# Two of four channel chunks of a depthwise convolution move from VectorE to GpSimd

## The chip, the cores and the metric

The kernel runs on one core of a Trainium2 chip. The metric is the device time of one execution in microseconds (us); the time given is the median of several runs.

## What is computed

A first block (RMS norm, a projection to 2560 columns, a conformer convolution beside a neighbourhood attention of 8 heads, an output projection, a gated feed-forward layer) and then two layers of a second kind (norm, projections, sparse attention, a convolution of 3 taps, gates, a feed-forward layer). All is float32, for 256 positions of width 1024. The change touches only the convolution of the first block:

```python
def conformer_conv(a, gate, dw_kernel, dw_bias, ln_g, ln_b):
    u = a * jax.nn.sigmoid(gate)                      # (1, 256, 512)
    pad = CONV_WIDTH // 2                             # CONV_WIDTH = 31
    y = lax.conv_general_dilated(u, dw_kernel[:, None, :], window_strides=(1,),
        padding=[(pad, pad)], dimension_numbers=("NWC", "WIO", "NWC"),
        feature_group_count=u.shape[-1])
    y = y + dw_bias
    y = layer_norm(y, ln_g, ln_b)                     # over the 512 channels
    return jax.nn.silu(y)
```

Its result is joined with that of the attention and goes through the output projection.

## The kernel before

Five engines run their own instruction lists and wait for each other on semaphores. Float32 matrix products are made of three passes: each weight unit (128 x 2048 numbers, 256 columns of a matrix) arrives in `raw` by a DMA of SyncE's queue (L359), ScalarE rounds it to `whi` (L744), VectorE computes the rest `wlo = raw - whi` (L1014, called "split" here), and TensorE multiplies hi by hi, hi by lo and lo by hi (L428 to L430). There are 6 buffers for raw units and 3 for split ones.

In the first block the projection has 10 units j = 0 to 9 (`A_OUT`). Channels lie on the partitions. Units 0 to 3 give the convolution's gate and value: `cu`, 4 chunks of 128 channels by 256 positions with a rim of zeros; VectorE writes chunks 0 and 1 of it at j = 2 and chunks 2 and 3 at j = 4 (L1128). Units 4 to 9 give q, k and v. At j = 6 and j = 8 VectorE normalises q and k (L1135 to L1139), and TensorE transposes them (L510). Ahead of its work at j, VectorE splits unit j + 2.

The convolution is 31 taps for each of 4 chunks, 124 instructions of 128x256 on VectorE: tap 0 is a TENSOR_SCALAR (L1101), each other one a SCALAR_TENSOR_TENSOR that multiplies a shifted view of `cu` with a column of `kcol` and adds to `y` (L1104). They come out of a generator, `conv_taps`, in the order chunks 0 and 1 for all taps, then chunks 2 and 3, each waiting for the one before the last. The list `TAPS_AT` says how many are issued at each j, `TAPS_AT_HEAD` how many in each of heads 0 to 5; head 6 issues all that are left.

The attention then runs head by head: TensorE makes the scores (L521, L524), VectorE adds the bias and takes the maximum (L1069, negated in L1073), ScalarE takes the exponential (L786), VectorE the reciprocal of the sum (L1147), then come the convolution's taps of this head; ScalarE normalises (L865), TensorE transposes (L535) and multiplies with v (L546). In each head TensorE also runs 5 matmuls on zeros (L481). In head 7 TensorE waits for all taps and takes the mean over the channels (L579), then VectorE subtracts it (L1156), ScalarE squares, TensorE takes the variance (L591), VectorE and ScalarE finish the LayerNorm and the gate, and the output projection starts.

GpSimd sets up constants in the first 4 us and is then idle until the rotary embedding of the second kind of layer, near 391 us; there it later also does the short convolution of that layer (L1350 to L1359), while VectorE splits units. `cB` is a buffer of 128x1024 which the first block does not use; ScalarE writes it at units 12 and 13 of each later layer.

Of the kernel before, what the change touches and what calls it, by code (L numbers as in the profile page):

```python
# [18 lines left out]
ALU = mybir.AluOpType  # L19
# [3 lines left out]
P = 128  # L23
D = 1024
T = 256
# [4 lines left out]
KA = DA // P  # L30
GRID_W, NA_ROWS, NA_COLS = 64, 8, 16
GRID_ROWS = T // GRID_W
TAPS = 31
# [40 lines left out]
LAYER_LINKS = 76  # L74
POOL_LINKS = 23

TAPS_AT = (0, 0, 8, 6, 8, 8, 6, 8, 6, 8)
TAPS_AT_HEAD = 8
DVE_TAPS = KA * TAPS


WARM_START, WARM_HEAD = 10, 5
# [42 lines left out]
def build(nc, d):  # L125
# [12 lines left out]
    with ExitStack() as ctx:  # L138
        def sb(name, shape, dt=F32):
            return ctx.enter_context(nc.sbuf_tensor(name, shape, dt))  # L140

        def sem(name):
            return ctx.enter_context(nc.semaphore(name))
# [18 lines left out]
        cu = sb("cu", [P, KA, T + 2 * PAD])  # L162
        y = sb("y", [P, KA, T])
        cB = sb("cB", [P, KA, T])
# [5 lines left out]
        kcol = sb("kcol", [P, TAPS * KA])  # L170
# [56 lines left out]
        par_sb = sem("par_sb")  # L227
# [24 lines left out]
        o_ps = sem("o_ps")  # L252
        o_hi = sem("o_hi")
        o_lo = sem("o_lo")
        conv_dve = sem("conv_dve")
        rden_ok = sem("rden_ok")
        ln_mu = sem("ln_mu")
# [46 lines left out]
        def a_unit(j, turns=0):  # L304
            return Unit(j, turns)
# [120 lines left out]
        def _(pe):  # L426
# [52 lines left out]
            def keep_warm(n, bank=col[0]):  # L479
                for _ in range(n):  # L480
                    pe.matmul(bank[:], zeros[:, 0:P], zeros[:], start=True, stop=True)  # L481
# [31 lines left out]
            def scores(a, h):  # L513
                pe.wait_ge(qk_T, 4 * a + 4)
                if h >= 2:
                    pe.wait_ge(s_max, HEADS * a + h - 1)
                off = DH * (h % 2)
                for t in range(NT):
                    out = S_BANK[h % 2][:, t * T:t * T + keys(a, t)]
                    windowed = isinstance(a, int)  # L520
                    mm = pe.matmul(out, qT[off:off + DH, h // 2, t * P:t * P + P], kT[off:off + DH, h // 2, 0:keys(a, t)],  # L521
                                   start=True, stop=not windowed)
                    if windowed:
                        mm = pe.matmul(out, ident16[:], wmask[:].rearrange("p r c -> p (r c)"), start=False, stop=True)  # L524
                mm.then_inc(s_ps, 1)

            def turn_probs(a, h):
                pe.wait_ge(p_ok, HEADS * a + h + 1)
                if h >= 1:
                    pe.wait_ge(p_T, HEADS * a + h)  # L530
                for kt in range(NT):
                    for t in range(NT):
                        if kt * P >= keys(a, t):
                            continue
                        tr = pe.transpose(T_BANK[:, kt * T + t * P:kt * T + t * P + P],  # L535
                                          expo[h % 2][:, t, kt * P:kt * P + P], ident[:])
                tr.then_inc(p_ps, 1)
# [20 lines left out]
            for j in range(A_OUT):  # L558
# [9 lines left out]
                if j == 7 or j == 8:  # L568
                    n = j - 7
                    pe.wait_ge(qk_tok, n + 1)  # L570
                    turn((qtok, ktok)[n], n)
            for h in range(HEADS):
                if h + 1 < HEADS:
                    scores(0, h + 1)
                else:

                    pe.wait_ge(conv_dve, DVE_TAPS)
                    for c in range(KA):
                        mm = pe.matmul(MU[:, 0:T], ones[:], y[:, c, :], start=c == 0, stop=c == KA - 1)  # L579
                    mm.then_inc(ln_mu, 1)  # L580
                keep_warm(WARM_HEAD, col[3])
                turn_probs(0, h)
                if h == 1:
                    pe.wait_ge(evac, A_OUT)
                if h >= 1:
                    values(0, h - 1)
# [420 lines left out]
        def _(dve):  # L1007
# [3 lines left out]
            def split(u, size=UNIT):  # L1011

                dve.wait_ge(w_hi, u.upto())
                dve.tensor_tensor(wlo[:, u.buf, 0:size], raw[:, u.slot, 0:size], whi[:, u.buf, 0:size].bitcast(F32),  # L1014
                                  ALU.subtract).then_inc(w_lo, 1)
# [75 lines left out]
            def conv_taps():  # L1091

                n = 0
                for chunks in ((0, 1), (2, 3)):
                    for w in range(TAPS):
                        for c in chunks:
                            if w:
                                dve.wait_ge(conv_dve, n - 1)
                            tap = kcol[:, w * KA + c:w * KA + c + 1]
                            if w == 0:  # L1100
                                ins = dve.tensor_scalar(y[:, c, :], cu[:, c, 0:T], tap,  # L1101
                                                        gcol[:, G_DWB + c:G_DWB + c + 1], ALU.mult, ALU.add)
                            else:
                                ins = dve.scalar_tensor_tensor(y[:, c, :], cu[:, c, w:w + T], tap, y[:, c, :],  # L1104
                                                               ALU.mult, ALU.add)
                            ins.then_inc(conv_dve, 1)
                            n += 1
                            yield c
# [13 lines left out]
            for j in range(A_OUT):  # L1122
# [8 lines left out]
                if j in (6, 8):  # L1131
                    n = (j - 6) // 2
# [8 lines left out]
                    split(a_unit(j + 2))  # L1141
                convolve(TAPS_AT[j])
            dve.wait_ge(bias_in, 16 * GRID_ROWS * GRID_ROWS)
            softmax_max(0, 0)
            for h in range(HEADS):
                dve.wait_ge(s_exp, NT * (h + 1))
                dve.reciprocal(rden[:, h % 2, :], den[:, h % 2, :]).then_inc(rden_ok, 1)  # L1147
                convolve(TAPS_AT_HEAD if h < HEADS - 2 else 4 * TAPS)
                if h + 1 < HEADS:
# [69 lines left out]
            with chain.loop(LAYERS, LAYER_LINKS) as l:  # L1219
# [6 lines left out]
                for j in range(L_CONV):  # L1226
# [12 lines left out]
                    if j == 5:  # L1239
                        for h in range(IDX_HEADS):  # L1240
                            dve.wait_ge(lgt_sb, IDX_HEADS * l + h + 1)
                            for t in range(NT):
                                n = P * (t + 1)
# [70 lines left out]
        @block.gpsimd  # L1314
        def _(pool):
            chain = Chain(pool, pool_chain)
            link = chain.link
            tmp = [rtmp[:, 0:2, :].rearrange("p a b -> p (a b)"), rtmp[:, 2:4, :].rearrange("p a b -> p (a b)")]
            link(pool.memset(ident[:], 0.0))
            pool.affine_select(out=ident[:], in_=ident[:], compare_op=ALU.not_equal, fill=1.0, base=0,  # L1320
                               pattern=[[-1, P]], channel_multiplier=1).then_inc(consts, 1)


            link(pool.memset(wmask[:], 0.0))
            n, half = GRID_W - NA_COLS, NA_COLS // 2
            for i, p0 in enumerate((0, GRID_W)):
                v = wmask[p0:p0 + GRID_W, :, :]

                pool.affine_select(out=v[:, :, 0:n], in_=v[:, :, 0:n], compare_op=ALU.is_ge, fill=OUTSIDE, base=half,
                                   pattern=[[0, GRID_ROWS], [1, n]], channel_multiplier=-1).then_inc(wmask_ok, 1)  # L1330
                pool.wait_ge(wmask_ok, 2 * i + 1)

                pool.affine_select(out=v[:, :, NA_COLS:GRID_W], in_=v[:, :, NA_COLS:GRID_W], compare_op=ALU.is_ge,
                                   fill=OUTSIDE, base=half - 1 - NA_COLS, pattern=[[0, GRID_ROWS], [-1, n]],
                                   channel_multiplier=1).then_inc(wmask_ok, 1)
                pool.wait_ge(wmask_ok, 2 * i + 2)
            pool.wait_ge(consts, 4)
            pool.tensor_copy(ident16[:], ident[:]).then_inc(wmask_ok, 1)


            pool.wait_ge(rope_in, 16)
            with chain.loop(LAYERS, POOL_LINKS) as l:
                n0 = A_OUT + L_CONV * l
                for n, tok in enumerate((qtok, ktok)):
                    pool.wait_ge(evac, n0 + 4 + 2 * n)
                    rotate(pool, link, tok[:].rearrange("p t (h d) -> p t h d", d=DH), HEADS, rtmp).then_inc(rope_tok, 1)
                    pool.wait_ge(rope_tok, 2 * l + n + 1)
                pool.wait_ge(lg_ok, l + 1)
                pool.wait_ge(evac, n0 + 12)
                link(pool.tensor_tensor(cu[:, :, CONV_K - 1:CONV_K - 1 + T], cC, cH, ALU.mult))  # L1350
                for w in range(CONV_K):
                    for c in range(KA):
                        tap = lg[:, LG_CONV + w * KA + c:LG_CONV + w * KA + c + 1]
                        out = y[:, c, :] if w == 0 else tmp[c % 2]
                        link(pool.tensor_tensor(out, cu[:, c, w:w + T], tap.broadcast_to([P, T]), ALU.mult))
                        if w:
                            link(pool.tensor_tensor(y[:, c, :], y[:, c, :], out, ALU.add))
                pool.wait_ge(evac, n0 + 14)
                pool.tensor_tensor(y[:], y[:], cB[:], ALU.mult).then_inc(c_ok, 1)  # L1359
# [42 lines left out]
```

## Time and profile before

| | |
|---|---|
| median of 3 runs | 1146.89 us (1146.83 to 1147.53) |
| the profiled execution | 1147.53 us, span in the trace 1145.5 us |
| TensorE matmul / weight load busy | 1094.4 us (96%) / 988.9 us (86%) |
| VectorE busy | 676.6 us (59%) |
| ScalarE busy | 548.8 us (48%) |
| GpSimd busy | 73.3 us (6%), 80 instructions |
| granted TensorE clock, mean | 0.982 of full speed |

Times in the trace are microseconds from the start of the span. The busy time of an engine is the union of its instructions' spans; a span is longer than the pace of such instructions in a row, as one starts before the last has ended.

### The profile page before, as it was taken

Reading aid. Unit: us, or ns where it says so; the run is one execution under the profiler, and the core shown is the slowest. Engines: PE = TensorE matmul, PEld = TensorE weight load, DVE = VectorE, ACT = ScalarE, POOL = GpSimd, SP = SyncE. Lnnn points to the kernel's source line nnn. Section 1 sums busy time; section 2 is a strip of 40 time slices with the busy share of each in tenths; the row PEclk is TensorE's granted clock in tenths of the full one; section 3 lists DMA queues with packets and bytes.
Section 4 is the critical chain, followed back from the end, with each engine's and each line's share of the span. In section 5 each row is a group of like instructions: output and inputs, shape, how many; then the busy total and the mean of one; then the engine's idle time right before and its main releaser. Section 6 shows DMA issues by size and latency. Waiting matters only on the chain.

```text
span 1145.5 us, 19040 instructions
## 1 busy us (share of the span) xinstructions
PE 1094.4 (96%) x7450; PEld 988.9 (86%) x7450; DVE 676.6 (59%) x1033; ACT 548.8 (48%) x718; POOL 73.3 (6%) x80
## 2 busy tenths in 40 slices
PE   6878799999998999999999999989999999999996
PEld 5875379999997999889799989879998988999995
DVE  5498866554455576647664555475665476555554
ACT  6254465434336444536554444464455555444442
POOL 0000000000000115300000000003080000000000
PEclk7989899999999999999999999999999999999998
DMA  7882034645634746227466564555532383656520
GB/s 220 226 289 73 1 111 148 220 162 168 220 110 157 221 148 184 75 75 259 146 210 193 183 183 156 184 163 170 173 122 74 123 300 105 210 181 191 176 90 37
DMA packets 149085, 184.38 MB, mean 161 GB/s; under 512 B 17358, under 2 KB 134304, under 8 KB 149024
## 3 DMA queue, kind: packets, MB, share of 16 engines
q1 hardware_dynamic: 148808, 183.43, 50.4%
q8 instruction: 41, 0.67, 0.2%
q14 instruction: 20, 0.16, 0.0%
q10 hardware_dynamic: 216, 0.11, 0.0%
HBM read 182.48 MB, written 1.97 MB: 161 GB/s over the span
## 4 chain that ended last, share of the span: by engine, by line
PE 82%; DVE 8%; SPq 3%; ACT 3%; issue 2%; DMA 1%; ACTq 0%; DVEq 0%
PE col L428 18%; PE col L430 17%; PE col L429 17%; PE acc L428 8%; PE acc L429 8%; PE acc L430 8%; DVE y L1104 4%; DVE wlo L1014 2%; SPq L381 1%; PE acc L546 1%; SPq L374 1%; PE acc L521 1%; ACT uhi L765 1%; SPq L359 1%; DVE ulo L1044 1%
## 5 line engine op out<-in xcount | busy, mean ns | idle before, releaser
L1014 DVE TENSOR_TENSOR wlo<-raw,whi 128x2048 fp32r<-128x2048 f32 (+1 forms) x179 | 390.5, 2186 | 189.6 <-ACT whi L744 187.1
L428 PE MATMUL col<-uhi,whi 128*128 128x256 f32 (+1 forms) x1392 | 398.5, 286 | 8.1 <-DVE ulo L1044 8.1
L430 PE MATMUL col<-uhi,wlo 128*128 128x256 f32 (+1 forms) x1392 | 395.7, 284 | 0.0
L429 PE MATMUL col<-ulo,whi 128*128 128x256 f32 (+1 forms) x1392 | 395.6, 284 | 0.0
L744 ACT ACTIVATE whi<-raw 128x2048 fp32r<-128x2048 f32 (+1 forms) x179 | 325.4, 1821 | 103.7 <-PE acc L430 76.7
L428 PEld LDWEIGHTS col<-uhi,whi 128*128 128x128 f32 (+1 forms) x1392 | 268.1, 193 | 14.2 <-issue 7.9
L429 PEld LDWEIGHTS col<-ulo,whi 128*128 128x128 f32 (+1 forms) x1392 | 268.2, 193 | 1.5
L430 PEld LDWEIGHTS col<-uhi,wlo 128*128 128x128 f32 (+1 forms) x1392 | 268.0, 193 | 0.0
L428 PE MATMUL acc<-whi,mhi 128*128 128x512 f32 x376 | 147.1, 391 | 0.6 <-DVE wlo L1014 0.6
L429 PE MATMUL acc<-wlo,mhi 128*128 128x512 f32 x376 | 146.8, 390 | 0.0
L430 PE MATMUL acc<-whi,mlo 128*128 128x512 f32 x376 | 146.3, 389 | 0.0
L428 PE MATMUL col<-whi,uhi 128*128 128x256 f32 x320 | 93.3, 292 | 6.3 <-DVE wlo L1014 6.3
L429 PE MATMUL col<-wlo,uhi 128*128 128x256 f32 x320 | 91.8, 287 | 0.0
L430 PE MATMUL col<-whi,ulo 128*128 128x256 f32 x320 | 91.7, 286 | 0.0
L430 PEld LDWEIGHTS acc<-whi,mlo 128*128 128x128 f32 x376 | 70.6, 188 | 15.1
L428 PEld LDWEIGHTS acc<-whi,mhi 128*128 128x128 f32 x376 | 70.7, 188 | 14.6 <-DVE wlo L1014 1.0
L429 PEld LDWEIGHTS acc<-wlo,mhi 128*128 128x128 f32 x376 | 70.8, 188 | 13.0
L990 ACT ACTIVATE xn<-col 128x512 f32<-128x512 f32 x32 | 19.1, 598 | 117.8 <-PE col L430 117.8
L428 PEld LDWEIGHTS col<-whi,uhi 128*128 128x128 f32 x320 | 62.8, 196 | 7.6 <-DVE wlo L1014 7.0
L429 PEld LDWEIGHTS col<-wlo,uhi 128*128 128x128 f32 x320 | 62.8, 196 | 0.0
L430 PEld LDWEIGHTS col<-whi,ulo 128*128 128x128 f32 x320 | 62.6, 196 | 0.0
L905 ACT ACTIVATE mhi<-xn 128x512 fp32r<-128x512 f32 x43 | 27.2, 632 | 73.7 <-DVE xn L1189 47.5
(194 smaller groups left out, 1089.7 us busy)
## 6 DMA issues: line engine op xcount, KB each, us to landing
raw<-in_w_in SPq DMA_DIRECT2D x52, 1024.0 KB, 5.8
raw<-in_w_mlp_up SPq DMA_DIRECT2D x32, 1024.0 KB, 5.7
raw<-in_w_mlp_down SPq DMA_DIRECT2D x32, 1024.0 KB, 4.9
raw<-in_w_gate SPq DMA_DIRECT2D x11, 1024.0 KB, 5.4
raw<-in_w_up SPq DMA_DIRECT2D x11, 1024.0 KB, 5.6
raw<-in_w_down SPq DMA_DIRECT2D x11, 1024.0 KB, 4.8
raw<-in_w_mix_out SPq DMA_DIRECT2D x8, 1024.0 KB, 6.0
raw<-in_w_out SPq DMA_DIRECT2D x4, 1024.0 KB, 12.3
```

What stands on the lines that cost most here:

```text
L359: sp.dma_start(dst, src).then_inc(landed[u.slot], 16)
L374: sp.dma_start(d["skew"][h], skew).then_inc(skew_in, 16)
L381: sp.dma_start(dst, d["skew"][:, r0 + r, :, :].rearrange("h q c -> q h c")).then_inc(bias_in, 16)
L428: pe.matmul(out, l_hi, r_hi, start=start, stop=False)
L429: pe.matmul(out, l_hi, r_lo, start=False, stop=False)
L430: return pe.matmul(out, l_lo, r_hi, start=False, stop=stop)
L521: mm = pe.matmul(out, qT[off:off + DH, h // 2, t * P:t * P + P], kT[off:off + DH, h // 2, 0:keys(a, t)], start=True, stop=not windowed)
L744: act.activation(whi[:, u.buf, 0:size], raw[:, u.slot, 0:size], ACT.Copy).then_inc(w_hi, 1)
L905: act.activation(mid(mhi, s), h.rearrange("p (c t) -> p c t", c=2), ACT.Copy).then_inc(ff_hi, 1)
L990: act.activation(mlp_h[s], col[s][:], ACT.Relu).then_inc(ff_act, 1)
L1014: dve.tensor_tensor(wlo[:, u.buf, 0:size], raw[:, u.slot, 0:size], whi[:, u.buf, 0:size].bitcast(F32), ALU.subtract).then_inc(w_lo, 1)
L1104: ins = dve.scalar_tensor_tensor(y[:, c, :], cu[:, c, w:w + T], tap, y[:, c, :], ALU.mult, ALU.add)
```

## The change

Of chunks 0 and 1, VectorE computes taps 0 to 3; taps 4 to 30 are done by GpSimd, two chunks in one instruction: 27 products of a shifted view of `cu` with the tap's column, broadcast along the positions, into two halves of `cB` by turns, and 27 sums into `y`. Each product is issued ahead of the sum of the tap before it. GpSimd starts when VectorE has issued and finished its 8 instructions on chunks 0 and 1 (`conv_dve`) and the parameters are there. VectorE does all of chunks 2 and 3, in other portions. TensorE waits at L579 for VectorE's 70 instructions and for GpSimd's 27 sums. The third range of the generator, from 4 + 27 to 31, is empty.

```diff
-TAPS_AT = (0, 0, 8, 6, 8, 8, 6, 8, 6, 8)
-TAPS_AT_HEAD = 8
-DVE_TAPS = KA * TAPS
+FIRST_TAPS, GP_SUMS = 4, 27
+TAPS_AT = (0, 0, 8, 0, 8, 8, 0, 1, 8, 4)
+TAPS_AT_HEAD = 4
+DVE_TAPS = KA * TAPS - 2 * GP_SUMS
...
+        conv_prod = sem("conv_prod")
+        conv_pool = sem("conv_pool")
...
                     pe.wait_ge(conv_dve, DVE_TAPS)
+                    pe.wait_ge(conv_pool, GP_SUMS)
...
-                for chunks in ((0, 1), (2, 3)):
-                    for w in range(TAPS):
+                for w0, w1, chunks in ((0, FIRST_TAPS, (0, 1)), (0, TAPS, (2, 3)), (FIRST_TAPS + GP_SUMS, TAPS, (0, 1))):
+                    for w in range(w0, w1):
                         for c in chunks:
-                            if w:
+                            if w == w0 and w:
+                                dve.wait_ge(conv_pool, GP_SUMS)
+                            elif w > w0:
                                 dve.wait_ge(conv_dve, n - 1)
...
+            prod = [cB[:, 0:2, :], cB[:, 2:4, :]]
+
+            def product(n):
+                w = FIRST_TAPS + n
+                tap = kcol[:, w * KA:w * KA + 2].unsqueeze(2).broadcast_to([P, 2, T])
+                pool.tensor_tensor(prod[n % 2], cu[:, 0:2, w:w + T], tap, ALU.mult).then_inc(conv_prod, 1)
+
+            pool.wait_ge(conv_dve, 2 * FIRST_TAPS)
+            pool.wait_ge(par_sb, 3)
+            product(0)
+            for n in range(GP_SUMS):
+                if n:
+                    pool.wait_ge(conv_pool, n)
+                if n + 1 < GP_SUMS:
+                    product(n + 1)
+                pool.wait_ge(conv_prod, n + 1)
+                pool.tensor_tensor(y[:, 0:2, :], y[:, 0:2, :], prod[n % 2], ALU.add).then_inc(conv_pool, 1)
```

## Rows read from the trace of the kernel before

**Rows 1.** Busy time by stretch: last six projection units; the heads.

```profile
core 0: us, PE busy (x) PEld busy (x) DVE busy (x) ACT busy (x) POOL busy (x), PEclk, DMA share, GB/s
56.70:94.20 37.50, 30.37 (x214) 29.25 (x214) 36.61 (x59) 19.28 (x20) 0.00 (x0) 0.86 0.78 268
94.20:136.50 42.30, 32.73 (x131) 15.41 (x129) 33.84 (x120) 19.16 (x52) 0.00 (x0) 0.92 0.04 13
```

**Rows 2.** Waits of TensorE, 30 to 170 us: total us, times, longest.

```profile
PE col L428 <- DVE wlo L1014: 4.8, 1, 4.8
PE acc L510 <- DVE ktok L1139: 4.8, 1, 4.8
PE col L579 <- DVE y L1104: 2.8, 1, 2.8
```

**Rows 3.** Timeline of VectorE before the heads: start, duration, instructions [idle before].

```profile
43.86 2.29 DVE L1014 TENSOR_TENSOR wlo<-raw,whi 128x2048 fp32r<-128x2048 f32 x1
...
56.73 2.29 DVE L1014 TENSOR_TENSOR wlo<-raw,whi 128x2048 fp32r<-128x2048 f32 x1 [8.21 <-ACT whi L744]
...
59.66 3.26 DVE L1104 SCALAR_TENSOR_TENSOR y<-cu,kcol,y 128x256 f32<-128x256 f32 x8
...
68.21 1.21 DVE L1135 TENSOR_REDUCE ss<-xn 128x16 f32<-128x1024 f32 x1
...
70.08 1.23 DVE L1139 TENSOR_TENSOR qtok<-qtok,rn 128x1024 f32<-128x1024 f32 x1
...
94.15 0.42 DVE L1069 CUSTOM_DVE_ANT_0 xn<-acc,big 128x256 f32<-128x256 f32 x1
```

**Rows 4.** Timeline of VectorE in the heads.

```profile
106.98 3.24 DVE L1104 SCALAR_TENSOR_TENSOR y<-cu,kcol,y 128x256 f32<-128x256 f32 x8
...
112.36 3.23 DVE L1104 SCALAR_TENSOR_TENSOR y<-cu,kcol,y 128x256 f32<-128x256 f32 x8
...
129.34 7.20 DVE L1104 SCALAR_TENSOR_TENSOR y<-cu,kcol,y 128x256 f32<-128x256 f32 x18
136.46 0.42 DVE L1069 CUSTOM_DVE_ANT_0 xn<-acc,big 128x256 f32<-128x256 f32 x1
```

**Rows 5.** Timeline of TensorE in one head.

```profile
109.80 0.70 PE L521 MATMUL acc<-kT,qT 64*128 64x256 f32 x2
...
111.38 1.24 PE L481 MATMUL col<-zeros 128*128 128x512 bf16 x5
113.85 0.66 PE L535 MATMUL acc<-ident,xn 128*128 128x128 f32 x4 [1.22 <-ACT xn L865]
116.97 1.05 PE L546 MATMUL acc<-prob,vtok 128*64 128x256 f32 x4 [2.47 <-DVE mlo L1088]
```

**Rows 6.** Timeline of GpSimd in the second block's convolution.

```profile
441.58 2.42 POOL L1350 TENSOR_TENSOR cu<-qtok,ktok 128x1024 f32<-128x1024 f32 x1 [31.48 <-ACT ktok L806]
444.08 2.54 POOL L1355 TENSOR_TENSOR y<-cu,lg 128x256 f32<-128x256 f32 x1
...
448.84 0.61 POOL L1355 TENSOR_TENSOR rtmp<-cu,lg 128x256 f32<-128x256 f32 x1
449.53 2.67 POOL L1357 TENSOR_TENSOR y<-y,rtmp 128x256 f32<-128x256 f32 x1
...
452.97 0.73 POOL L1357 TENSOR_TENSOR y<-y,rtmp 128x256 f32<-128x256 f32 x1
...
466.83 2.37 POOL L1359 TENSOR_TENSOR y<-y,cB 128x1024 f32<-128x1024 f32 x1 [0.16 <-POOL y L1357]
```

**Rows 7.** Timeline of VectorE over the same stretch.

```profile
443.34 2.81 DVE L1014 TENSOR_TENSOR wlo<-raw,whi 128x2048 fp32r<-128x2048 f32 x1 [1.49 <-ACT whi L744]
446.07 0.83 DVE L1259 TENSOR_SCALAR wk<-wk 128x512 f32<-128x512 f32 x1
...
449.09 2.50 DVE L1014 TENSOR_TENSOR wlo<-raw,whi 128x2048 fp32r<-128x2048 f32 x1 [2.19 <-ACT whi L744]
...
467.36 0.42 DVE L1069 CUSTOM_DVE_ANT_0 xn<-acc,wk 128x256 f32<-128x256 f32 x1
...
467.82 1.41 DVE L1073 TENSOR_SCALAR nmx<-mx 128x2 f32<-128x2 f32 x1
```

## The prediction

> **What bounds the kernel now.** I read the table by stretches first, because the page's shares are averages and the change touches only the first block's convolution. In the stretch of the last six projection units VectorE is busy for 36.6 of 37.5 us and TensorE for 30.4 [rows 1]: VectorE is the bound there. In the stretch of the eight heads neither is full (33.8 and 32.7 of 42.3 us), GpSimd does nothing at all in either, and the DMA share is 0.04 in the second, so nothing is prefetched there that a shorter or longer stretch would help or hurt. The waits of TensorE say the same: 4.8 us for a weight split and 4.8 us for the normalised K in the first stretch, and 2.8 us at L579 for the last tap before the mean of the LayerNorm [rows 2]. Then the timeline of VectorE, for the marks the sum runs on: after the split at 43.86 VectorE has only taps left until unit 6 lands and is split at 56.73; the first softmax maximum starts at 94.15 [rows 3]. From there the heads go at a fixed pitch, tap groups start at 106.98 and 112.36, so 5.38 us a head, and the last 18 taps (from 129.34) end in the maximum of head 7 at 136.46 [rows 4]. What follows (mean, variance, gate, output projection) is one chain that the change does not touch, and after it TensorE is the bound to the end. So I forecast the time at which head 7's maximum, and with it L579, can start (136.5 now), and carry the difference to the end one to one.
>
> **What the change removes.** 54 of VectorE's 124 tap instructions. The last 18 take 129.34 to 136.46 [rows 4], 0.396 us each, so 21.4 us of VectorE time leave. By place: between the split at 56.73 and the first maximum it now does 8+8+0+1+8+4 = 29 taps instead of 44, 15 fewer, 5.9 us. Per head 4 instead of 8: a pitch of VectorE of 5.38 - 4 x 0.396 = 3.80 us. After head 6 it does 70 - 37 - 24 = 9 taps instead of 18. The last 6 (6 + 15 + 24 + 9 = 54) are those behind the split at 43.86, and they were hidden: VectorE idles 8.21 us after them [rows 3].
>
> How far can the heads follow? TensorE's own work for one head, read without its waits, is 1.58 us of scores (109.80 to 111.38), 1.2 of warming matmuls, 0.6 of transposes and 1.05 of values [rows 5]: 4.4 us. So the pitch of a head falls to 4.4, not to 3.8; seven of them are 30.8 us.
>
> **What it adds: 54 GpSimd instructions** of 128x512, 27 products and 27 sums, from the moment the 8 first taps are done (43.9; GpSimd waits on the taps and on the parameters, and queued behind that wait is only the rotary work at 391 us, far away). No row shows a 128x512 GpSimd instruction, so I bound it. A product of 128x256 takes 0.61 us, one of 128x1024 2.42 [rows 6], a straight line, 1.21 for 512. A 128x256 sum takes 0.73 [rows 6]; doubled 1.46, by the slope of the products 1.21; I take 1.3. With the 0.08 us between dependent instructions that the same rows show, now and then hidden since the product doesn't wait for the sum in front of it, one instruction costs 1.27 us and all of them 68.6 us (bounds 65 and 76). GpSimd alone would be done at 43.9 + 68.6 = 112.5, well before 136.5. The question is whether it is alone.
>
> **It is not: it and VectorE block each other.** The rows that decide are in the second block, where GpSimd already does a convolution beside the splits. GpSimd's product at 444.08 takes 2.54 us where its twin takes 0.61, its sum at 449.53 takes 2.67 where 0.73 is normal [rows 6]. VectorE ran splits from 443.34 and 449.09: GpSimd finished 0.5 to 0.6 us after them, that is, it stood still for the whole split. It also goes the other way: those two splits take 2.81 and 2.50 us instead of 2.29, and both began while a GpSimd instruction was running (441.58 + 2.42, 448.84 + 0.61); and the negation at 467.82, of only 128x2 elements, takes 1.41 us and ends with the GpSimd instruction of 466.83 to 469.20 [rows 6, 7]. The maximum at 467.36, under the same GpSimd instruction, takes its normal 0.42 us [rows 7]: it reads one operand from PSUM and one from SBUF. So what collides is a split (two SBUF tensors in) and a SBUF-to-SBUF tensor_scalar. A tap reads two SBUF tensors, cu and y, like a split. I count it as colliding.
>
> The Trainium skill, page "SBUF — State Buffer", section "Who interferes with whom", goes further than these rows: a VectorE instruction with two SBUF inputs contends with any GpSimd instruction that reads SBUF, whoever is second waits for the whole of the other, and a shared pair of ports is the reason. The rows agree for splits (2.54 and 2.67 us); for taps no run here shows it yet. By the rule the sum is the one below, 1178; by the rows of splits alone it would be the rival at 1141.
>
> Who gets the turn when both always want it? The split of 443.34 was followed at once by the tensor_scalar at 446.07, which took 0.83 us [rows 7], while GpSimd's waiting product ended at 446.62, so it had run from 446.01: GpSimd got in between two VectorE instructions queued back to back. So I let them alternate, one for one. One turn of GpSimd costs VectorE 1.15 us (the mean 1.25 less 0.1, since the split held up at 443.34 went ahead some 0.1 before the span of GpSimd's instruction closed).
>
> **The sum.** GpSimd's first product stands until the split of 43.86 is through, 46.0. To 56.7 it has the port alone: 8 instructions. From 56.73 VectorE's work to the first maximum is 37.4 - 5.9 = 31.5 us; in it are 6 splits, one product for cu, 2 normalisations like that at 70.08 and 29 taps, 38 colliding instructions. 38 x 1.15 = 43.7 us. The first maximum comes at 56.7 + 31.5 + 43.7 = 131.9 instead of 94.15. TensorE, with 30 us of work in 75, does not limit this. GpSimd has done 8 + 38 + some 3 in gaps such as the reduction at 68.21 (1.21 us, one tensor in) [rows 3], 49; the last 5 fall on head 0, whose 4 taps wait one turn each: 4.6 less the 0.6 us by which TensorE's pitch exceeds VectorE's, 4.0. Then seven heads 30.8, and the 9 taps after head 6, 5 more than the pitch holds: 2.0 less 0.6, 1.4. Maximum of head 7 at 131.9 + 4.0 + 30.8 + 1.4 = 168.1, against 136.5: +31.6 us. The profiled execution took 1147.5 us, 0.6 above the median; 1147.5 + 31.6 = 1179.1 on its scale, 1178.5 on that of the median. I say **1178**.
>
> The two new waits. L579's wait for 27 sums: behind it are queued the mean, head 7's transposes and the last values, and VectorE's subtraction waits for the mean; in this sum GpSimd is done near 138 and the wait costs nothing. If that cover goes, it is the first rival. The wait inside the tap generator is never issued: its range (4 + 27 to 31) is empty. The scratch for the products is cB, which is first written over at unit 12 of the second block, at no cost. TensorE idles more before the heads, and the clock granted there is 0.86 already [rows 1]; if the heads begin at the 1.2 GHz level, the first one or two are up to 4 us longer; I take nothing and keep it in the range.
>
> **Rivals.** *VectorE keeps the turn.* Chains of taps overlap one another, so the port may not come free until a chain ends; then VectorE is hardly delayed and GpSimd is what comes last. The time follows from the port alone: 46.0 + GpSimd 68.6 + VectorE's colliding work after 46.0 (6 splits 13.2, 62 taps 24.6, the rest 3) = 155.4, when L579 could start, 18.9 us later than now: 1166. For it: the overlap of the taps; against it: the turn at 446.01. It is also about the floor for any course in which taps and GpSimd exclude each other; with the lower bound of 65 us it is 1162.
>
> *Taps don't collide, splits do* (the other side, faster). First maximum: 94.15 - 5.9 + some 9 waits of 0.6 = 93.7; seven heads and the longer last one, 126. GpSimd: 46.0 + 68.6 + 16 (6 splits, cu, 2 normalisations) = 130.6. L579 starts at the later one, 5.9 earlier than now: 1141 (with GpSimd's lower bound 1137). The sign turns where VectorE's colliding work after 46.0 falls under 136.5 - 46.0 - 68.6 = 21.9 us; with the taps it is 41, without them 16. Only the taps' other opcode speaks for it, their two SBUF tensors speak against it.
>
> *No collision of weight in this part at all.* First maximum at 88.3, seven heads to 120: 16 us gained, 1131. The waits of [rows 6, 7] speak against it.
>
> **Chances.** Alternation (1170 to 1190) 0.62; VectorE keeps the turn, or something between (1160 to 1170) 0.23; only splits collide 0.09; no collision 0.01; a mixture that lands near zero 0.02, and 0.03 for slower beyond 1190. The range 1160 to 1190 reaches over the first two; its lower end is the floor just worked out, its upper one the sum with GpSimd's sum at 1.46 us (43 turns, half of them 0.16 longer, 3.4), the cold heads (4) and a GpSimd that keeps its turn over product and sum (3). Runs of the kernel before lie within 0.7 us, so 0.2%, 2.3 us, is about what can be told from no change. Faster 0.10, same 0.02, slower 0.88.
>
> **What the profile after would show.** A mean span of L1104 well above 1 us while GpSimd works, where 8 in a row now take 3.24; GpSimd's 128x512 instructions of 1.2 to 1.5 us where alone and longer by a tap's 0.3 to 0.4, or by a split's 2, where not; the first maximum near 132; a head pitch near 4.4 once GpSimd is done; GpSimd's last sum near 138, and L579 waiting for VectorE or nobody. If L579 waits for GpSimd and the first maximum is near 95, the first rival holds. If 8 taps still take 3.2 us while GpSimd works, taps don't collide and the forecast is wrong in sign. A GpSimd instruction of 128x512 far below 1.2 us would take most of the loss away.

## The result and the profile after

The changed kernel takes 1163.78 us (median of 4 runs, 1162.89 to 1164.91), the kernel before 1146.86 in the same session: a ratio of 1.0155, interval 1.0133 to 1.0178, some 17 us slower. Twelve further runs of the changed kernel lie between 1162.2 and 1169.7 us; the median of all 16 is 1163.7. The direction was forecast and the time lies in the range, but the forecast of +31.6 us was nearly double.

Line numbers have moved: a split is now L1018, a tap L1110 (tap 0 L1107), the maximum L1073, the mean L583, GpSimd's product L1352 and its sum L1363. First the busy times of the two stretches that answer to [rows 1], the columns as there (the first is now 64.1 us long instead of 37.5):

```profile
57.50:121.60 64.10, 37.85 (x225) 34.32 (x225) 63.20 (x42) 19.27 (x21) 62.53 (x41) 0.74 0.47 161
121.60:153.50 31.90, 28.21 (x115) 14.34 (x116) 23.25 (x86) 18.96 (x52) 4.80 (x4) 0.83 0.00 1
```

VectorE and GpSimd are both "busy" for nearly the whole first stretch, 63.2 and 62.5 of 64.1 us. That is the trap of this profile: VectorE has 15 taps less there than before and shows 27 us more, since the span of an instruction contains its waiting for the other engine. TensorE's waits in the changed kernel (total us, times, longest), which answer to [rows 2]:

```profile
PE col L431 <- DVE wlo L1018: 16.1, 3, 7.7
PE acc L538 <- ACT xn L869: 13.4, 1, 13.4
PE acc L513 <- DVE qtok L1145: 5.1, 1, 5.1
```

Its waits for splits grew from 4.8 to 16.1 us, and it stands 13.4 us before the first transposed head. The wait for taps or for GpSimd's sums at L583 is not in the list at all. Now VectorE's timeline, against [rows 3] and [rows 4]:

```profile
57.55 2.87 DVE L1018 TENSOR_TENSOR wlo<-raw,whi 128x2048 fp32r<-128x2048 f32 x1 [11.82 <-ACT whi L748]
...
75.27 10.48 DVE L1110 SCALAR_TENSOR_TENSOR y<-cu,kcol,y 128x256 f32<-128x256 f32 x8
85.67 1.21 DVE L1141 TENSOR_REDUCE ss<-xn 128x16 f32<-128x1024 f32 x1
...
121.61 0.41 DVE L1073 CUSTOM_DVE_ANT_0 xn<-acc,big 128x256 f32<-128x256 f32 x1
...
129.78 1.65 DVE L1110 SCALAR_TENSOR_TENSOR y<-cu,kcol,y 128x256 f32<-128x256 f32 x4
131.35 0.42 DVE L1073 CUSTOM_DVE_ANT_0 xn<-acc,big 128x256 f32<-128x256 f32 x1
...
139.28 0.42 DVE L1073 CUSTOM_DVE_ANT_0 xn<-acc,big 128x256 f32<-128x256 f32 x1 [0.26 <-issue]
...
153.48 0.42 DVE L1073 CUSTOM_DVE_ANT_0 xn<-acc,big 128x256 f32<-128x256 f32 x1
```

Eight taps take 10.4 us (75.27 to 85.67), 1.30 each, instead of 3.2. The reduction right behind them, one tensor in, keeps its 1.21 us while GpSimd goes on. Four taps at 129.78, when GpSimd is done, take their normal 1.65. The first maximum comes at 121.6 instead of 94.2, head 7's at 153.5 instead of 136.5: 17.0 us, which is also the difference of the two spans (1162.5 - 1145.5). In this pair of traces nothing is lost or won behind it. GpSimd's timeline in the same kernel, alone, beside taps, and at its end:

```profile
53.66 1.04 POOL L1352 TENSOR_TENSOR cB<-cu,kcol 128x512 f32<-128x512 f32 x1
54.66 1.26 POOL L1363 TENSOR_TENSOR y<-y,cB 128x512 f32<-128x512 f32 x1
56.00 1.04 POOL L1352 TENSOR_TENSOR cB<-cu,kcol 128x512 f32<-128x512 f32 x1
...
78.80 1.46 POOL L1363 TENSOR_TENSOR y<-y,cB 128x512 f32<-128x512 f32 x1
80.34 1.11 POOL L1352 TENSOR_TENSOR cB<-cu,kcol 128x512 f32<-128x512 f32 x1
81.41 1.47 POOL L1363 TENSOR_TENSOR y<-y,cB 128x512 f32<-128x512 f32 x1
82.95 1.11 POOL L1352 TENSOR_TENSOR cB<-cu,kcol 128x512 f32<-128x512 f32 x1
...
123.88 2.68 POOL L1363 TENSOR_TENSOR y<-y,cB 128x512 f32<-128x512 f32 x2
```

Alone a product and a sum take 2.34 us (53.66 to 56.00), 1.17 each. Beside taps they take 2.61 (80.34 to 82.95), 1.30 each: the pace of a tap there. The two engines alternate one for one. But the price is uneven: GpSimd loses 0.13 us per turn, VectorE 0.90 (1.30 less the 0.40 of a tap alone).

### The profile page after: what moved, and what is told of

It reads as the page before. It is cut to its first block, busy times and chain, and to the rows that moved or that the text cites. A ratio compares the mean times of both kernels' runs of the same rounds, so it can differ in the third digit from the quotient of the medians.

```text
span 1162.5 us, 19038 instructions
## 1 busy us (share of the span) xinstructions
PE 1096.7 (94%) x7450; PEld 991.8 (85%) x7450; DVE 690.1 (59%) x979; ACT 548.4 (47%) x718; POOL 154.2 (13%) x134
## 4 chain that ended last, share of the span: by engine, by line
PE 81%; DVE 10%; SPq 3%; ACT 3%; issue 2%; DMA 1%; ACTq 0%; DVEq 0%
PE col L431 18%; PE col L432 17%; PE col L433 17%; PE acc L431 8%; PE acc L432 8%; PE acc L433 8%; DVE y L1110 4%; DVE wlo L1018 2%; SPq L384 1%; PE acc L549 1%; PE acc L524 1%; SPq L377 1%; ACT uhi L769 1%; SPq L362 1%; DVE ulo L1048 1%
## 5 line engine op out<-in xcount | busy, mean ns | idle before, releaser
L1018 DVE TENSOR_TENSOR wlo<-raw,whi 128x2048 fp32r<-128x2048 f32 (+1 forms) x179 | 395.9, 2216 | 191.4 <-ACT whi L748 191.0
```

## The experiments

Each ratio is against runs of the kernel before on the same chip, whose median was 1147.4 us (first four) and 1147.8 us (last three).

**What is left of the gain without GpSimd.** From the changed kernel:

```diff
-                    pe.wait_ge(conv_pool, GP_SUMS)
...
-            product(0)
-            for n in range(GP_SUMS):
...
-                pool.tensor_tensor(y[:, 0:2, :], y[:, 0:2, :], prod[n % 2], ALU.add).then_inc(conv_pool, 1)
```

> The changed kernel without GpSimd's 54 instructions and the wait for them; taps 4 to 30 of chunks 0 and 1 are left out of the result. If the loss is nothing but collisions, what stays is the gain of 54 fewer taps: first softmax maximum near 94.2 - 5.9 = 88.3, heads at the pitch of 3.8 to 4.2 us that the changed kernel shows, head 7's maximum near 118 instead of 136.5, about 1128. Rival, that the new portions of taps or the new waits cost the time: not below the kernel before, 1147 or more.

Measured 1127.2 us, ratio 0.9821 (0.9796 to 0.9845). VectorE's timeline:

```profile
81.76 3.25 DVE L1109 SCALAR_TENSOR_TENSOR y<-cu,kcol,y 128x256 f32<-128x256 f32 x8
...
88.72 0.42 DVE L1072 CUSTOM_DVE_ANT_0 xn<-acc,big 128x256 f32<-128x256 f32 x1
...
114.81 3.63 DVE L1109 SCALAR_TENSOR_TENSOR y<-cu,kcol,y 128x256 f32<-128x256 f32 x9
```

The first maximum is at 88.7 (88.3 expected) and the last 9 taps end near 118.4. So the offload as such is worth 20 us, and GpSimd's presence costs 1163.8 - 1127.2 = 37: the whole loss and more. The new portions of taps cost nothing. The new wait is left out here, but in the changed kernel TensorE did not stand at it (L583 is not in the list above).

**GpSimd beside the old kernel.** The kernel before, all taps on VectorE, and GpSimd computing for nobody:

```diff
...
+            pool.wait_ge(conv_dve, 8)
...
+            for n in range(27):
...
+                if n + 1 < 27:
+                    product(n + 1)
+                pool.wait_ge(conv_prod, n + 1)
+                pool.tensor_tensor(prod[n % 2], prod[n % 2], cu[:, 0:2, 4 + n:4 + n + T], ALU.add).then_inc(conv_pool, 1)
```

> The kernel before, all 124 taps on VectorE in the old portions, and beside it 54 GpSimd instructions of the same shapes, into scratch that nobody waits for. Collision theory: 9 or so run in the gap before 57, some 3 in port-free moments, 42 cost VectorE 0.87 us each: + 36 us, near 1183, and 8 taps take 10.5 us. Rival (the loss comes of what the convolution waits for): 1147.

Measured 1183.8 us, ratio 1.0318 (1.0294 to 1.0342). VectorE's timeline, eight taps beside GpSimd and eight after it:

```profile
61.14 9.99 DVE L1106 SCALAR_TENSOR_TENSOR y<-cu,kcol,y 128x256 f32<-128x256 f32 x8
...
127.20 3.24 DVE L1106 SCALAR_TENSOR_TENSOR y<-cu,kcol,y 128x256 f32<-128x256 f32 x8
```

GpSimd's, alone in the gap (a product and the sum behind it take 2.26 us, so 1.13 each):

```profile
55.33 1.04 POOL L1348 TENSOR_TENSOR cB<-cu,kcol 128x512 f32<-128x512 f32 x1
...
57.59 2.97 POOL L1348 TENSOR_TENSOR cB<-cu,kcol 128x512 f32<-128x512 f32 x1
```

Nothing here depends on GpSimd, and it costs 36 us. A tap takes 1.24 us (61.14 to the split at 71.06), so a turn costs 0.84 here, where GpSimd's sums are a little shorter than those into `y`. That shows the collision of taps themselves, which the trace of before could only suggest from splits. It is also what the Trainium skill's page "SBUF — State Buffer", section "Who interferes with whom", says of VectorE instructions with two SBUF inputs.

**GpSimd writing only.**

```diff
...
+            for n in range(120):
+                if n:
+                    pool.wait_ge(conv_pool, n)
+                pool.memset(cB[:, 0:2, :], 0.0).then_inc(conv_pool, 1)
```

> As the idle twin, but GpSimd runs 120 dependent memsets of 128x512, which read nothing. If what collides is the reading of SBUF by both, nothing happens: 1147 and 8 taps in 3.2 us. If any GpSimd instruction holds VectorE's taps up, the taps stretch as in the changed kernel while the memsets run (1 us or so more for each): 1165 or more.

Measured 1149.6 us, ratio 1.0021 (1.0008 to 1.0033). GpSimd's memsets, then VectorE's timeline beside them:

```profile
43.55 70.10 POOL L1348 MEMSET cB<- 128x512 f32 x120 [39.45 <-DVE y L1106]
```

```profile
65.12 3.25 DVE L1106 SCALAR_TENSOR_TENSOR y<-cu,kcol,y 128x256 f32<-128x256 f32 x8
...
95.03 0.37 DVE L1075 TENSOR_SCALAR nmx<-mx 128x2 f32<-128x2 f32 x1
...
98.21 1.01 DVE L1103 TENSOR_SCALAR y<-cu,kcol,gcol 128x256 f32<-128x256 f32 x2
...
106.12 0.57 DVE L1075 TENSOR_SCALAR nmx<-mx 128x2 f32<-128x2 f32 x1
...
111.90 0.61 DVE L1075 TENSOR_SCALAR nmx<-mx 128x2 f32<-128x2 f32 x1
```

For 70 us GpSimd was occupied, and taps and splits did not notice: 8 taps in 3.25 us, the first maximum at 94.2 as before. So taps collide with GpSimd's products and sums, which read SBUF, and not with its memsets, which only write; the section of the Trainium skill named above makes the same exception. SBUF-to-SBUF tensor_scalars can wait even here: three of the four negations under the memsets show 0.37, 0.57 and 0.61 us where they have 0.17 in the kernel before, the two tap 0 instructions 1.01 where they have 0.73. The negation stands in each head's chain; head 7's maximum came at 139.3, 2.8 us late. The small loss was not expected. These waits make 1.3 us of the 2.8. Another 1.3 are waits of 0.93 and 1.17 us for TensorE's scores before two later maxima, where the kernel before waits once, for 0.76; why they grew was not tested.

**Half the size, twice the number.**

```diff
...
+                for c in range(2):
+                    tap = kcol[:, w * KA + c:w * KA + c + 1].broadcast_to([P, T])
+                    pool.tensor_tensor(cB[:, c, :], cu[:, c, w:w + T], tap, ALU.mult).then_inc(conv_prod, 1)
+                for c in range(2):
+                    pool.wait_ge(conv_prod, 2 * n + c + 1)
+                    pool.tensor_tensor(cB[:, c, :], cB[:, c, :], cu[:, c, w:w + T], ALU.add).then_inc(conv_pool, 1)
...
```

> As the idle twin with each GpSimd instruction cut in two, 108 of 128x256. If each VectorE tap waits for the one whole GpSimd instruction that has the turn, a tap's price falls with its size, from 0.9 to about 0.4 us, 8 taps in 6 to 6.5 us, but there are twice as many turns, so the total stays near that of the idle twin, + 34 us, 1181. If the price of a turn were a fixed one, the taps would stay at 1.3 us and the total rise towards 1200 and more.

Measured 1179.2 us, ratio 1.0279 (1.0254 to 1.0303). VectorE's timeline, a group of taps and the split behind it:

```profile
61.18 6.31 DVE L1106 SCALAR_TENSOR_TENSOR y<-cu,kcol,y 128x256 f32<-128x256 f32 x8
67.41 2.70 DVE L1016 TENSOR_TENSOR wlo<-raw,whi 128x2048 fp32r<-128x2048 f32 x1
```

GpSimd's timeline in the gap, where it is alone:

```profile
52.80 1.19 POOL L1350 TENSOR_TENSOR cB<-cu,kcol 128x256 f32<-128x256 f32 x2
...
55.34 1.18 POOL L1350 TENSOR_TENSOR cB<-cu,kcol 128x256 f32<-128x256 f32 x2
```

A tap now takes 0.78 us (61.18 to 67.41), a price of 0.38 a turn instead of the idle twin's 0.84. So the price follows the size of the GpSimd instruction and is not a fixed one. Alone a half takes 0.63 us (four in 52.80 to 55.34), so some 0.25 of it leave VectorE free; of a whole one it was 1.13 - 0.84 = 0.29. As that share comes once per turn, twice the turns cost a little less in all: 31.8 us instead of 36.4. Cutting the work up does not take the loss away.

**GpSimd only in the gap.** From the changed kernel:

```diff
-FIRST_TAPS, GP_SUMS = 4, 27
-TAPS_AT = (0, 0, 8, 0, 8, 8, 0, 1, 8, 4)
-TAPS_AT_HEAD = 4
+FIRST_TAPS, GP_SUMS = 4, 5
+TAPS_AT = (0, 0, 8, 0, 8, 6, 6, 6, 6, 8)
+TAPS_AT_HEAD = 8
```

> The changed kernel with 5 products and sums instead of 27: GpSimd works only in the gap from 43.6 to 57 in which VectorE has no split to make; VectorE does 114 taps in portions like the old ones. GpSimd takes 10 taps in the gap, where VectorE alone had done 6: 4 taps fewer behind the gap, 1.6 us saved, perhaps one collision of 1 us: 1146. Rival, that GpSimd's help is worth its 10 taps: 1143.

Measured 1145.5 us, ratio 0.9989 (0.9976 to 1.0002): not clear of no change. It excludes the rival's 4 us (0.9965): GpSimd's 10 taps displaced 6 that VectorE had done there for nothing. Whether the 1.6 us of the other four stay is not shown. VectorE's timeline behind the gap:

```profile
55.48 2.88 DVE L1018 TENSOR_TENSOR wlo<-raw,whi 128x2048 fp32r<-128x2048 f32 x1 [9.50 <-ACT whi L748]
58.28 1.77 DVE L1134 TENSOR_TENSOR cu<-vtok 128x512 f32<-128x512 f32 x1
```

GpSimd's last two sums (from 54.95 to 59.50) were not through when unit 6 landed. The split takes 2.88 us instead of 2.29 and the product for `cu` 1.77 instead of 0.69: two collisions, 1.7 us together. From this split to the first maximum it is 37.4 us, as in the kernel before, so in this trace they take back what the four taps saved.

**VectorE fills its own gap**, the kernel before with

```diff
-TAPS_AT = (0, 0, 8, 6, 8, 8, 6, 8, 6, 8)
-TAPS_AT_HEAD = 8
+TAPS_AT = (0, 0, 8, 26, 6, 6, 4, 6, 4, 4)
+TAPS_AT_HEAD = 7
```

> The kernel before with other portions and nothing on GpSimd: 26 taps instead of 6 behind the split of unit 5, where VectorE idles 8.2 us, and 20 fewer behind. VectorE does 20 taps in 7.9 us of idle time; all of it should come off the end: 1139. Rival, that TensorE or the weights set the pace once VectorE has fewer taps there: 1142 to 1147.

Measured 1141.0 us, ratio 0.9941 (0.9920 to 0.9962): 6.8 us faster. VectorE's timeline:

```profile
46.34 10.39 DVE L1104 SCALAR_TENSOR_TENSOR y<-cu,kcol,y 128x256 f32<-128x256 f32 x26
57.55 2.29 DVE L1014 TENSOR_TENSOR wlo<-raw,whi 128x2048 fp32r<-128x2048 f32 x1 [0.82 <-ACT whi L744]
...
89.27 0.42 DVE L1069 CUSTOM_DVE_ANT_0 xn<-acc,big 128x256 f32<-128x256 f32 x1
...
115.61 0.42 DVE L1069 CUSTOM_DVE_ANT_0 xn<-acc,big 128x256 f32<-128x256 f32 x1 [1.32 <-issue]
...
121.97 0.42 DVE L1069 CUSTOM_DVE_ANT_0 xn<-acc,big 128x256 f32<-128x256 f32 x1 [1.30 <-issue]
...
131.30 0.42 DVE L1069 CUSTOM_DVE_ANT_0 xn<-acc,big 128x256 f32<-128x256 f32 x1
```

The idle time of 8.21 us before the split of unit 6 [rows 3] is down to 0.82. In this execution head 7's maximum is 5.2 us earlier (131.3 against 136.5), not 7.9: unit 6 happened to land 0.8 us later, and in heads 5 and 6 VectorE waits for TensorE's scores, 1.3 us each, where the kernel before waits once, for 0.8. So of the 2.7 us missing 0.8 are chance and 1.9 are TensorE's pace, the rival's idea in small. TensorE's timeline and the stretch 112.5 to 120.0 (columns as in [rows 1]) show what stands behind these waits:

```profile
110.67 1.94 PE L546 MATMUL acc<-prob,vtok 128*64 128x256 f32 x4 [2.07 <-DVE mlo L1088]
112.54 1.22 PE L521 MATMUL acc<-kT,qT 64*128 64x256 f32 x2
...
120.17 0.70 PE L521 MATMUL acc<-kT,qT 64*128 64x256 f32 x2
```

```profile
112.50:120.00 7.50, 7.50 (x20) 3.48 (x19) 4.98 (x18) 1.80 (x6) 0.00 (x0) 0.51 0.01 3
```

After TensorE had waited 2.07 us for a split of the attention's output (L1088), its granted clock was 0.51 for these 7.5 us, the 1.2 GHz level, and a pair of score products took 1.22 us instead of 0.70. The kernel before has the same dip, 0.50 from 118.5 to 125.3, behind the wait of 2.47 us in [rows 5].

**GpSimd in VectorE's port-free windows.** On top of the one before, 4 products and 4 sums, each released by a count of taps or of maxima (`s_max` counts the negations):

```diff
...
+            gates = iter([(conv_dve, 46), (conv_dve, 56)] + [(s_max, h + 1) for h in range(6)])
...
+                pool.wait_ge(*next(gates))
+                pool.tensor_tensor(prod[0], cu[:, 0:2, w:w + T], tap, ALU.mult).then_inc(conv_prod, 1)
+                pool.wait_ge(conv_prod, n + 1)
+                pool.wait_ge(*next(gates))
+                pool.tensor_tensor(y[:, 0:2, :], y[:, 0:2, :], prod[0], ALU.add).then_inc(conv_pool, 1)
...
```

> As the one before, and GpSimd takes 8 taps in 8 instructions, each released where VectorE has nothing that reads two SBUF tensors for 1.2 us or more: behind the taps of j = 5 and j = 7 (the reduction) and behind each of the first 6 maxima (ScalarE's exponentials). If the price is the collision and not the use of GpSimd, 8 taps more come off, 3.2 us, less a tenth or two per window: 1136 to 1137. Rival, that an instruction that needs 1.04 to 1.26 us does not fit the 1.33 us window: back to 1139 or above.

Measured 1135.6 us, ratio 0.9897 (0.9873 to 0.9920): 11.8 us faster than the kernel before, and the best of all that compute the whole result. GpSimd's and VectorE's timelines around head 0:

```profile
89.58 1.04 POOL L1356 TENSOR_TENSOR cB<-cu,kcol 128x512 f32<-128x512 f32 x1 [10.20 <-DVE nmx L1077]
93.77 1.27 POOL L1359 TENSOR_TENSOR y<-y,cB 128x512 f32<-128x512 f32 x1 [3.15 <-DVE nmx L1077]
```

```profile
88.45 0.43 DVE L1073 CUSTOM_DVE_ANT_0 xn<-acc,big 128x256 f32<-128x256 f32 x1
90.67 2.05 DVE L1111 SCALAR_TENSOR_TENSOR y<-cu,kcol,y 128x256 f32<-128x256 f32 x5
92.65 0.42 DVE L1073 CUSTOM_DVE_ANT_0 xn<-acc,big 128x256 f32<-128x256 f32 x1
```

The product of 89.58 ends at 90.62, the taps start at 90.67 and take their normal 2.05 us. The same kind of instruction that costs 0.90 us in the changed kernel costs nothing here.

The step from the kernel before this one is 5.4 us, more than the 3.2 of 8 taps, and the surplus is not GpSimd's help. TensorE in the same stretch as above, and at the mean over the channels:

```profile
112.50:120.00 7.50, 7.45 (x36) 4.01 (x36) 6.63 (x23) 3.03 (x9) 0.00 (x0) 1.00 0.00 1
```

```profile
124.72 3.66 PE L583 MATMUL col<-y,ones 128*128 128x256 f32 x8 [4.35 <-DVE y L1111]
```

Here TensorE had waited only 1.28 us for L1092 and its granted clock stayed at 1.00, so the two waits for scores (2.6 us) are gone; unit 6 came 0.8 us earlier. With the 8 taps that makes the 6.7 us by which head 7's maximum is earlier (124.6 against 131.3). Behind it 1.3 are lost: TensorE now stands 4.35 us before the mean, and the mean takes 3.66 us at a granted clock of 0.54, where the kernel before takes 1.99. That the clock stayed up because of the new portions was not tested.

## Why the prediction was right in sign and wrong in size

- **The bound and the mark.** Right for this change: 17.0 us at head 7's maximum, 17.0 in the spans, 16.9 in the medians. In the traces of the experiments the two differ by up to 1.6 us (without GpSimd the mark is 18.1 us earlier, the span 19.7 shorter), so "one to one" is a little too strong.
- **The removed taps.** Right: without GpSimd the first maximum was expected at 88.3 and came at 88.7.
- **GpSimd's duration.** 1.27 us forecast, 1.17 measured alone (1.04 the product, 1.26 to 1.29 the sum). The straight line through the 128x256 and 128x1024 products of [rows 6] gave 1.21 for a product, 0.17 too much: the instruction it took for the long end reads two full tensors, this one a tensor and a broadcast column. That difference is a guess at the cause; no run separates it.
- **Taps collide like splits, one for one.** Right, shown by the idle twin; the prediction had it from the two tensors in SBUF and from one turn seen at 446.01.
- **The price of a turn is the term that was mis-sized.** Forecast 1.15 us, the GpSimd span less 0.1. Measured 0.90 a tap in groups of taps, and over the whole stretch (121.61 - 57.55 - 31.5) / 38 = 0.86. That is 11 of the 14.6 us by which head 7's maximum was forecast too late (168.1 against 153.5). About 0.1 of the difference is GpSimd's shorter instruction. The rest is that a span of GpSimd is not the time for which it blocks: of 1.17 us, 0.27 leave VectorE free, so the rule that the prediction quotes, that the second waits for the whole of the other, is too strong here. The split held up at 443.34 [rows 7] had shown 0.14 of this at the end of a span; where the rest lies is open.
- **The pitch of a head.** Forecast 4.4 us for all seven, as TensorE's own work. Measured 3.8 for the first heads after GpSimd's end (127.57 to 131.35 to 135.16), which is VectorE's own 3.80 of the prediction: the scores for them were made ahead, and TensorE did not hold VectorE up. Only from the maximum at 139.28 on does VectorE wait for scores, and the pitch is 4.2, TensorE's; without GpSimd it is 3.8 and then 4.2 as well. The 4.4 was a sum of spans [rows 5], which overlap, so it is too long by some 0.2. Over the seven heads that makes 1.9 us, and head 0 with its collisions, 6.0 us instead of 8.4, another 2.4. Unit 6 was split 0.8 us later than in the trace of before, which goes the other way: in the traces of the seven experiments and of both kernels that split starts between 55.5 and 57.8.
- **The rivals.** The time, 1163.8, lies where "VectorE keeps the turn" put it (1166), and that rival is still wrong: by it the first maximum would be near 95 and L583 would wait for GpSimd. It came at 121.6, GpSimd was done at 126.6, 27 us before head 7's maximum, and L583 did not wait for it. A reader of the total alone would have taken the wrong one. As a floor for all courses it does not hold as worked out either: head 7's maximum came at 153.5, under its 155.4. It added both engines' paces, 1.27 and 0.396 us, where a tap and a GpSimd instruction together take 1.30. "Only splits collide" (1141) is refuted by the idle twin, "no collision" by the same.
- **The cold clock.** The granted clock did fall, 0.74 in the first stretch against 0.86 [rows 1], and 0.83 in the heads against 0.92. After the wait of 13.4 us it was 0.50 from 125.2 to 131.0, the 1.2 GHz level, and a pair of score products took 1.22 us instead of 0.70. Taking nothing for it was right: from the second maximum to head 7's it is 25.9 us, and 25.9 too without GpSimd, where the granted clock in the heads is 1.00.

## What to carry to other kernels

Before work moves from VectorE to GpSimd, ask what VectorE runs at the same time: where that reads two SBUF tensors, one GpSimd instruction of 128x512 cost it 0.90 us here and saved it one tap of 0.40, a losing trade, and so it was at half the size (0.38 for half a tap, 0.20). Put such GpSimd work where VectorE reduces, works from PSUM or waits, released by a semaphore, and size it to the window. And look first for idle time that the engine itself can fill: a change of two constants brought 6.8 us, while the offload lost 17.

## What the runs showed of the hardware that was not expected

The exclusion is lopsided: per turn a 128x256 tap costs GpSimd 0.13 us and GpSimd's 128x512 instruction costs VectorE 0.90. Busy time on either engine contains the wait for the other, so two engines at 98% of a stretch of 64.1 us did together what alone takes VectorE 31.3 us (57.38 to 88.72 without GpSimd) and GpSimd 48 (41 instructions of 1.17). And a SBUF-to-SBUF tensor_scalar of 128x2 can wait even for GpSimd's memsets (up to 0.61 us instead of 0.17), which taps and splits ignore.
